# Later reciprocal multiplies in the window attention, and later waits of the last output groups, in a two-layer streaming step

### What is the reference?

```python
def swa_core(q, k, v, bias, key_valid, sink):      # window attention, layer 1
    s = einsum('bnqhgd,bnkhd->bnhgqk', q, k) * SWA_HD ** -0.5 + bias
    m = jnp.maximum(jnp.max(s, axis=-1), sk)
    p = jnp.exp(s - m[..., None])
    den = jnp.sum(p, axis=-1) + jnp.exp(sk - m)
    p = p / den[..., None]
    return einsum('bnhgqk,bnkhd->bnqhgd', p, v)

def mem_attend(qm, mk, mv):                        # 4 heads over 256 memory tokens
    p = jax.nn.softmax(einsum('bqhd,bkhd->bhqk', q, mk) * MEM_HD ** -0.5, axis=-1)
    return einsum('bhqk,bkhd->bqhd', p, mv)

def gate_out(o, om, z, w):
    return (jnp.concatenate([o, om], axis=-1) * jax.nn.silu(z)) @ w

xp = xp + rmsnorm(gate_out(o_p, om_p, z_p, w_out[i]), post_norm[i])
```

### What does the change do?

In `layer1_order` the step `n` of a unit moves from behind the unit's scores to the next place of the list, behind the copy of the next group and the copy of the turned tiles, and so behind the remaining gate steps of its own place. The first output groups (`c` = 0) wait for the same units as before. A last output group (`c` = 1) waited for the products of all units in front of all of its matmuls; now it waits for the third window unit there, does the first half of its contraction, which reads that unit's tiles, and then waits for the memory's. The first sum of squares of the output moves behind the turning of the second half.

```diff
     turns = {i + 1: (x + "t", g) for i, (x, g) in enumerate(OWN) if x != "out1"}
-    order = []
+    order, scored = [], []
     for i, x in enumerate(OWN[:-2]):
         order.append(x)
         if i in turns:
             order.append(turns[i])
+        order += [("n", u) for u in scored]
         order += [(step, u) for step in ("v", "t") for u, at in enumerate(sh.when[step]) if at == i]
...
             if u == scored[0]:
                 order.append(gates[1])
-            order.append(("n", u))
...
-            for i, (g, _) in enumerate(units):
-                if c or g in (0, 1):
-                    pair_step_done(pe, ("v", i), "free")
-            if (half, c) == (1, 1):
-
+            for u, (g, _) in enumerate(units):
+                if g in ((2,) if c else (0, 1)):
+                    pair_step_done(pe, ("v", u), "free")
+            if c:
                 multiply_group(out, p, gated, KT, False, range(0, KT // 2))
-                moved(pe, ("out1", 0))
-                turn_tiles(("y1t", 0), y_tok[:, 0, :])
+                for u, (g, _) in enumerate(units):
+                    if g == "m":
+                        pair_step_done(pe, ("v", u), "free")
+                if half:
+                    moved(pe, ("out1", 0))
+                    turn_tiles(("y1t", 0), y_tok[:, 0, :])
                 i = multiply_group(out, p, gated, KT, False, range(KT // 2, KT))
             else:
-                i = multiply_group(out, p, gated, c * KT, not c)
+                i = multiply_group(out, p, gated, 0, True)
...
-        sum_outputs(0)
         moved(pe, ("out1", 1))
         turn_tiles(("y1t", 1), y_tok[:, 1, :])
+        sum_outputs(0)
         sum_outputs(1).then_inc(S("sum_done"), 1)
```

### What does the profiler show before the change?

One profiled execution on the slowest core, in us unless ns is written; L12 is line 12 of the kernel. 1 busy time (PEld: TensorE's weight loads), 2 busy tenths in 40 slices (PEclk: granted clock), 3 DMA queues, 4 the chain that ended last, 5 costly groups with the idle time before them and its releaser, 6 DMA issues.

```text
span 479.0 us, 8611 instructions; the slowest of 8 cores (461.6 to 479.0 us)
## 1 busy us (share of the span) xinstructions
PE 437.8 (91%) x3066; PEld 397.3 (83%) x3066; DVE 277.8 (58%) x513; ACT 182.7 (38%) x291; POOL 152.9 (32%) x68
## 2 busy tenths in 40 slices
PE   0897999994999999999999999999998899989992
PEld 0786999994899989999999999999998898655661
DVE  1869831131288367866676787768778831465412
ACT  3663411113534145455334545543574300043400
POOL 0443374325743255445555434552000000000000
PEclk9998999995999999999999999999999999999996
DMA  6987222265702164346543333335866999999801
GB/s 160 302 270 186 103 91 89 89 169 157 261 20 97 47 217 144 111 181 225 180 139 104 132 98 96 123 135 169 321 216 221 336 325 346 284 360 346 324 1 28
DMA packets 28556, 86.27 MB, mean 180 GB/s; under 512 B 5348, under 2 KB 8476, under 8 KB 28380
## 3 DMA queue, kind: packets, MB, share of 16 engines
q1 hardware_dynamic: 26780, 85.26, 54.3%
q10 hardware_dynamic: 1728, 0.39, 0.4%
HBM read 82.18 MB, written 4.64 MB: 181 GB/s over the span
## 4 chain that ended last, share of the span: by engine, by line
PE 75%; DVE 10%; DMA 5%; issue 3%; ACT 3%; SPq 1%; POOL 0%; DVEq 0%; ACTq 0%; POOLq 0%
PE ps L704 74%; DMA prompt_w_in<-weights 4%; DVE prompt_w_lo L1433 2%; PE ps L707 1%; DMA prompt_mem_tok<-mem 1%; DVE prompt_mh_lo L1394 1%; ACT prompt_prob L1341 1%; ACT prompt_w_hi L1155 1%; DVE prompt_x_sq L1405 1%; DVE prompt_bias L1714 1%; DVE prompt_yT L1381 1%; DVE prompt_carry L1605 1%; POOL prompt_w_lo L685 0%; DVE prompt_stat L1771 0%; ACT prompt_prob L1224 0%
## 5 line engine op out<-in xcount | busy, mean ns | idle before, releaser
L685 POOL TENSOR_TENSOR prompt_w_lo<-prompt_w_in,prompt_w_hi 128x1024 fp32r<-128x1024 f32 x64 | 152.7, 2410 | 176.3 <-ACT prompt_w_hi L1155 99.0
L704 PE MATMUL ps<-prompt_h,prompt_w_hi 128*128 128x384 f32 (+1 forms) x448 | 137.6, 379 | 6.1 <-POOL prompt_w_lo L685 6.1
L1155 ACT ACTIVATE prompt_w_hi<-prompt_w_in 128x1024 fp32r<-128x1024 f32 x88 | 90.9, 1051 | 69.8 <-DMA prompt_w_in<-weights 69.7
L704 PE MATMUL ps<-prompt_h,prompt_w_lo 128*128 128x192 f32 (+1 forms) x352 | 102.8, 292 | 0.0
L704 PEld LDWEIGHTS ps<-prompt_h,prompt_w_hi 128*128 128x128 f32 x448 | 84.9, 192 | 13.6 <-issue 6.3
L704 PEld LDWEIGHTS ps<-prompt_h,prompt_w_lo 128*128 128x128 f32 x352 | 68.5, 195 | 4.2
L704 PE MATMUL ps<-prompt_w_hi,prompt_h 128*128 128x256 f32 x384 | 70.0, 284 | 1.0 <-DVE prompt_mem_v L1462 1.0
L704 PEld LDWEIGHTS ps<-prompt_w_hi,prompt_h 128*128 128x128 f32 x384 | 60.1, 192 | 1.5 <-issue 1.5
L704 PE MATMUL ps<-prompt_w_lo,prompt_h 128*128 128x256 f32 x192 | 54.3, 283 | 0.0
L704 PEld LDWEIGHTS ps<-prompt_w_lo,prompt_h 128*128 128x128 f32 x192 | 36.8, 192 | 0.0
L704 PE MATMUL ps<-prompt_u,prompt_w_hi 128*128 128x384 f32 x128 | 36.8, 360 | 0.0
(11 more groups left out here) (182 smaller groups left out, 687.4 us busy)
## 6 DMA issues: line engine op xcount, KB each, us to landing
prompt_w_in<-weights SPq DMA_DIRECT2D x88, 512.0 KB, 4.6
prompt_w<-weights SPq DMA_DIRECT2D x26, 1024.0 KB, 19.4
prompt_mem_tok<-mem SPq DMA_DIRECT2D x4, 512.0 KB, 5.7
prompt_x_tok<-x SPq DMA_DIRECT2D x4, 512.0 KB, 13.0
bias_full<-bias_rows SPq DMA_DIRECT2D x12, 96.0 KB
prompt_bias<-bias_full SPq DMA_DIRECT2D x1, 1152.0 KB, 22.2
out_mk<-prompt_mem_kT SPq DMA_DIRECT2D x2, 512.0 KB, 16.5
out_mv<-prompt_mem_v SPq DMA_DIRECT2D x2, 512.0 KB, 13.9
```

The source lines that it names most:

```text
L685: G.tensor_tensor(w_lo[:, s, :, :], w_in[:, s, :, :], w_hi[:, s, :, :].bitcast(F32), ALU.subtract).then_inc(S("w_lo_done"), 1)
L704: return nc.tensor.matmul(out, lhs, rhs, start=start, stop=True, skip_group_check=True)
L1155: A(w_hi[:, w % RING, :, :], w_in[:, w % RING, :, :], ACT.Copy).then_inc(S("w_hi_done"), 1)
```

### What were the times without the change?

| | before |
|---|---|
| time, median of 3 | 480.96 us |
| time of the profiled execution | 480.64 us |
| span of its slowest core (core 1) | 479.0 us |
| spans of the 8 cores | 461.6 to 479.0 us |
| TensorE busy (slowest core) | 437.8 us, 91% |
| VectorE busy | 277.8 us, 58% |
| ScalarE busy | 182.7 us, 38% |
| mean granted TensorE clock of core 1 | 0.978 |

### What was expected?

TensorE was taken to set the pace of the last 70 us, with four waits of 3.6 us in all; 1.6 - 0.2 + 1.0 - 0.6 = 1.8 us saved, from 480.96 to 479.2 us, range 478.0 to 481.2.

### What happened to the run time?

Change in run time: -0.34%.

The change took 0.34% off the time: 479.99 us against 481.66 us (medians of 20 executions each), ratio 0.9966 with a 95% interval of 0.995 to 0.9983. The ratios here leave executions with a disturbed clock out. As a time the ratio is 1.6 us, within 0.8 us to 2.4 us.

The account below looks back on a forecast made before the run.

Parts of the forecast that it names:

- The wait for the gate's copy: TensorE's longest wait, for the copy of the gate's projection: gone with the second unit's multiply behind the copies, 1.6 us saved.
- The second unit's transposes: TensorE's transposes of the second unit then wait for its later multiply: about 0.2 us given back, an estimate.
- The wait for the memory unit's product: TensorE's wait in front of the contraction: vanishes with half an output group in front of it, 1.0 us saved.
- The memory unit's multiply behind the gate's last step: On VectorE, the multiply lands about 0.6 us later; TensorE's wait for its transposes grows from 0.4 to about 1.0 us.
- The place of the first sum of squares: Second transposes placed before this sum: gains nothing, its 1.1 us only moves into the 0.6 us wait for ScalarE's squares.
- The way it could have been slower: VectorE's later multiplies push transposes of several units, 1 us at each of three, and bunched copies: about 481.6 us.

### Why was the prediction right, and what it missed?

The forecast was 479.2 us, 1.8 us less than the 480.96 us first measured. Measured were a ratio of 0.9966 (0.995 to 0.9983), which is 1.6 us of 481.66 us, and in the traces 1.75 us less for the changed stage, from the first transposes of the gate's projection to the last residual add: 52.62 us before, 50.87 us after, where all seven prompt cores lie within 0.05 us of each other.

**The main cause.** TensorE sets the pace of the last 50 us, and two of its waits are gone: the one for VectorE's copy of a gate's projection (1.6 us) and the one for the memory unit's product in front of the last output groups (1.0 us). Part of it is given back in a third, for the memory unit's probabilities, which grew from 0.4 to 1.1 us. Each part was measured by itself. With the list's order alone the stage took 51.9 us, 0.7 less; with the output groups' waits alone it took 51.6 us, 1.0 less (both on cores whose TensorE clock stayed up); together that is the 1.75 us of the whole.

**The wait for the gate's copy: 1.6 us forecast as saved, 1.44 measured.** VectorE walks its list in order and stood in the second unit's reciprocal and multiply, waiting for ScalarE, while the copy that TensorE needed stood behind. The forecast put the whole wait down to that one multiply. It made 1.1 us of it: with it alone moved, the wait fell to 0.5 us. The first unit's multiply, moved too, brought 0.3 us more. A gap of about 0.15 us is left: the gate's last step, which waits for ScalarE as well, still starts ahead of the copy (at 426.79 us, the copy at 427.13 us, on core 0 after), and the transposes start 0.26 us behind the copy's end in both kernels.

**The second unit's transposes: 0.2 us forecast as given back, 0.10 measured** (a stretch of 12.71 us became 12.81). The 0.2 us was an estimate for which no row was given.

**The wait for the memory unit's product: 1.0 us forecast, 1.03 measured** (a stretch of 21.42 us became 20.38 to 20.39 with these waits alone). Half of an output group, four of whose eight steps read another unit's tiles, fills it.

**The memory unit's multiply behind the gate's last step: 0.6 us forecast as lost, 0.65 measured.** With it put back ahead of that step the wait was 0.42 us again and the stage 50.2 us. So the same rule, "multiply later", gained at one unit and lost at the other: at the first the copy behind it was what TensorE waited for, at the second the multiply itself was.

**The place of the first sum of squares: nothing forecast, 0.02 us measured**, left alone and moved alone.

**The way it could have been slower** was that later multiplies hold up the transposes of several units and bunch VectorE's copies. Only the memory unit's transposes were held up by more than 0.1 us; VectorE was busy for 58% of the span before and 57% after.

**How near the sum came is in part luck.** In the sum 1.6 - 0.2 + 1.0 - 0.6 the first saving is 0.16 us too large and the first loss 0.1 us too large, and the two nearly cancel. The whole time can't confirm a sum to a tenth of a us, as its interval is 0.8 to 2.4 us; the stage in the traces can.

**What was missed** is the clock: the sum takes each wait at its own length and has no term for what follows it. The 1.6 us wait sometimes cost as much again: within 2 us behind it TensorE's granted clock fell to half, from 2.4 to 1.2 GHz, and the next work took 1.6 us longer (a stretch of 14.3 us instead of 12.71). It was so on one of seven prompt cores in the kernel before, on five of seven with the output groups' waits alone changed, and on three of seven with the sum of squares alone moved: 9 of 21 with that wait, and none of 35 in the five kernels where it was gone or at most 0.5 us. This comes on top of the 1.75 us and can't be told from the scatter in the whole time, as the slowest core decides and varies by itself. It isn't all gain, either: in kernels without the long wait, five of 35 cores lost some 1.65 us in the last stretch instead. Three of them lost it behind the 1.06 us wait for the memory unit's probabilities (in two kernels that have the new order), and two behind the 1.0 us wait for the memory's product.

Taken together, the clock fell in this stage, while TensorE still had work, on 9 of 21 cores with the long wait and on 5 of 35 without it, and each time within 2 us behind the end of a wait of at least 0.96 us. In the same eight traces it also fell ahead of the stage, on 8 of 56 prompt cores between 359 and 372 us, each time within 2 us behind a wait of 1.9 to 2.8 us for VectorE's sum of the squares of the first layer's output; on core 0 after the change such a wait of 2.5 us left it at full. Falls in the first 125 us were not looked into. So a wait stood ahead of every fall counted here, but most waits had none behind them, and what decides on which cores it happens stays open.

The Trainium skill, "TensorE: Matmul & The Clock Gate", Part 1, says that a monitor sets the array's clock by how busy TensorE has recently been, between 1.2 and 2.4 GHz, and that it runs freely, so that the same kernel meets it at another point from run to run. The traces agree on the two levels (1.00 and 0.50 of full speed) and show the chance from core to core: within one execution, with the same code and the same wait of 1.6 to 1.7 us, it fell on one, five and three of seven cores.

### What carries over to other kernels?

On an engine that walks one list in order, an instruction that waits for another engine should stand behind whatever the bottleneck engine needs next; but look unit by unit, since where the bottleneck waits for that very result (here the memory unit's probabilities), the same move costs. A wait on all inputs in front of a contraction can be split at the inputs that are late; that took the full 1.0 us away, with nothing given back. To see effects of under half a per cent, measure the changed stage between two marks in the trace on every core: after the change it repeated within 0.05 us on seven cores, where 19 of the 20 whole times lay between 477.6 and 481.5 us. Look at the granted clock of each core first, as a fall of it added 1.6 us to the stage.

### What I had not expected of the hardware

A wait of only 1.6 us in a stage where TensorE is otherwise nearly always busy was followed within 2 us by a granted clock of 0.50 on 9 of 21 cores, for some 3 us, at a price of 1.6 us: the wait then cost twice its length. Waits of 1.0 and 1.1 us were followed by it too, on fewer cores (five of 35 in the kernels that had lost the longer wait). In the kernel whose longest waits in this stage were 0.4 and 0.8 us, none of its seven prompt cores showed it, which is too few to say that it can't happen there.
